# Attention and retrieval pieces start 6 to 8 half-steps later in the gather loop, and two late v half-steps land in u buffers

## Chip, core and metric

The kernel runs on one core of a Trainium2 chip. Its engines are TensorE (PE in the profile, its weight loads PEld), VectorE (DVE), ScalarE (ACT), GpSimd (POOL) and SyncE (SP), each with a program of its own, joined by semaphores. The metric is the device time of one execution in microseconds; three runs of the kernel before gave a median of 2193.57 us.

## Reference

One step of a one-layer decoder over 512 prompt tokens and 8 x 4 sample tokens, model width 1024, f32. An input projection feeds sparse attention (8 query heads with compressed, selected and sliding-window branches) and an mLSTM group; a projection and a normalisation give h; then comes the PEER layer, with which the change has to do:

```
q  = h @ w_pq                                # 8 heads x 2 halves x 128
ts, ti = top_k(q . sub_keys, 16)             # per half
fs, fpos = top_k(all 16 x 16 sums, 16)       # 16 experts a head
g  = softmax(fs);  u = u_tab[eidx];  v = v_tab[eidx]
a  = gelu(sum_d x*u)                         # 128 experts a token
y  = sum_k (g*a)[k] * v[k]
out = LayerNorm(ALPHA*h + y)
```

So each token reads 128 rows of u and 128 of v (4 KB each), at places that are known only when its retrieval is done.

## The kernel before

Tokens are worked in five tiles: four of 128 prompt tokens (t = 0 to 3) and one of the 32 sample tokens (t = 4). A first part, up to about 500 us, does the input projection, the mLSTM, attention, projection and retrieval for tiles 0 and 1 (of tile 1 the retrieval itself is still to come). Then the loop over half-steps begins, which is the rest of the program.

A half-step h is four expert slots of a tile: 32 half-steps a prompt tile (0 to 127) and 8 for the sample tile (128 to 135), `N_HALL` = 136. For each of them GpSimd issues four indirect DMAs that gather u rows and four that gather v rows, 128 rows of 4 KB each (0.52 MB a DMA, 2.10 MB for four). The ring `uv` has eight buffers of 2 x 1024 words a partition, one half for u, the other for v; `buf(h, r) = 4 * (h % 2) + r`, so u and v each have room for two half-steps. A v half-step comes `LAG_V` = 8 half-steps after its u. GpSimd's loop:

```
for h in range(N_STEP - 1):
    load_u(h + 1)          # waits until dots of half h-1 are done
    if h >= LAG_V: load_v(h - LAG_V)   # waits until half g-2 is multiplied
    load_chunk(...)        # cache pages, at hand-set half-steps
```

DVE multiplies each gathered u row with x and sums it (`dot_rows`, line 2077, which writes the product back into the u half). After eight half-steps ACT takes the gelu, DVE multiplies by the gates (`weigh_rows`), ACT spreads the weights into a block pattern (`spread_weights`), and TensorE multiplies it with the v rows (`add_half`, 16 matmul instructions, helper line 834), adding into two PSUM banks that hold a tile's y. The gather lines are 793 (u) and 804 (v).

All other work of the loop stands between these, in an order written out by hand. `AFTER[k]` is the half-step after which piece k runs on PE, ACT and DVE; each engine takes the pieces of half-step h in its program before its own share of that half-step. Pieces 0 to 48 (`K0` = 49) are attention of tiles 2 and 3, their projection, normalisation and the queries for their retrieval (`w_out`, `w_pq` come by SP's queue, behind semaphores that these pieces raise). Then come 16 compression steps of the sample's cache, three pieces each (8 for keys, 8 for values), 28 pieces of the sample's attention and 10 of its projection and queries. `R_AFTER[k]` gives the half-step for each of the 16 parts of a tile's retrieval on DVE (tiles 1 to 3; 7 parts for the sample): eight of top-16 on scores, one that builds sums, four of top-16 on the sums, two one-hot lookups of 2048 words a partition, and the gates. Before the gates, ACT takes an exponential (`gate_exp`, line 1463), for which it waits in its program until DVE is through the second lookup. A tile's retrieval must be over before GpSimd asks for its first u: half-steps 32, 64, 96 and 128. At half-steps 41, 73, 105 (`Y_AT`) a tile's y is complete: ACT copies it (line 1682) and DVE does the final normalisation, between its dots and its retrieval part of that half-step.

In program order, DVE does at half-step h: the pieces, dots of h+1, the final normalisation if due, the weights if h is 7 modulo 8, the retrieval parts. TensorE does the pieces and then `add_half(h - 9)`.

Of the kernel before, what the change touches and what calls it, by code (L numbers as in the profile page):

```python
# [14 lines left out]
D = 1024  # L15
KC = D // P
SEQ, DB, DT = 512, 8, 4
# [108 lines left out]
def program(nc, i, o):  # L126

    ctx = ExitStack()
    with ctx:
# [4 lines left out]
        def sem(name):  # L134
            return ctx.enter_context(nc.semaphore(name))
# [272 lines left out]
        uv = [p6.take(2 * D) for _ in range(NR)]  # L408
# [112 lines left out]
        s_free = sem("v_halves_multiplied")  # L521
        s_ur = [sem(f"expert_u_loaded{k}") for k in range(NR)]
        s_vr = [sem(f"expert_v_loaded{k}") for k in range(NR)]
        s_dot = sem("dots_done")
# [32 lines left out]
        def before_in_slot(n):  # L557

            earlier = [m for m in range(NC_P, n) if SLOT[m] == SLOT[n]]
            return earlier[-1] if earlier else None  # L560
# [11 lines left out]
        K0 = K_Q + 10  # L572
# [10 lines left out]
        N_HALL = N_HP + HALVES[PT]  # L583
# [6 lines left out]
        def half_slots(h):  # L590
            t = max(t for t in range(TILES) if H0[t] <= h)
            return t, 4 * (h - H0[t])

        def buf(h, r):
            return 4 * (h % 2) + r

        PER_R, PER_RS = 16, 7
        AFTER = list(range(K0))
        AFTER += [50 + 5 * st // 2 + (0, 0, 1)[k] for st in range(DB) for k in range(3)]
        AFTER += [70 + 2 * st + (0, 0, 1)[k] for st in range(DB) for k in range(3)]  # L600
        AFTER += [86]
        AFTER += [87 + k for k in (0, 0, 1, 2, 3, 4, 5, 5, 6, 7, 8, 9, 10, 11, 11, 12, 13, 14, 15, 16, 16, 17, 18, 19, 20, 21, 21, 22)]
        AFTER += [109 + k for k in (0, 2, 2, 3, 4, 5, 6, 7, 8, 8)]
        R_AFTER = [1 + 5 * k // 3 for k in range(PER_R)]
        R_AFTER += [43, 44, 45, 46, 47, 48, 49, 49, 50, 50, 51, 52, 53, 54, 55, 56]
        R_AFTER += [57 + k for k in range(PER_R)]
        R_AFTER += [118, 118, 119, 119, 120, 120, 121]
        assert len(AFTER) == N_PIECES and AFTER == sorted(AFTER) and AFTER[-1] < N_HP - 1
        assert len(R_AFTER) == (PT - 1) * PER_R + PER_RS and R_AFTER == sorted(R_AFTER)
        assert all(R_AFTER[PER_R * t - 1] < H0[t] - 1 for t in range(1, PT)) and R_AFTER[-1] < N_HP - 1  # L610

# [10 lines left out]
        def retrievals_at(h):  # L622

            return [k for k in range(len(R_AFTER)) if R_AFTER[k] == h]

# [121 lines left out]
        def rest_gpsimd(pool):  # L747
            pool.dma_start(pages, i["pages"]).then_inc(s_pg, 16)
            pool.wait_ge(s_ci, 1)
            pool.wait_ge(s_omix, 1)  # L750
            pool.wait_ge(s_p2w, P2W)
            pool.wait_ge(s_sc, 16)
            pool.wait_ge(s_kvo, 32)
            for v in range(2):
                rows16 = o[("p_kc", "p_vc")[v]].rearrange("(c k) (n d) -> c n k d", k=CS, n=NKV)
                dst16 = ring_p[v][0:PCH, :].rearrange("p (n k d) -> p n k d", n=NKV, k=CS)
                for kvh in range(NKV):
                    pool.dma_start(dst16[:, kvh], rows16[:, kvh]).then_inc(s_ga[v], 16)  # L758
            src = {("cmp", 0): "kcmp", ("cmp", 1): "vcmp", ("slc", 0): "kslc", ("slc", 1): "vslc"}

            def load_chunk(n):
                what, v, b = GA[n]
                last = before_in_slot(n)
                if last is None and SLOT[n] == 0:
                    pool.wait_ge(s_idx, PT)
                elif last is None:
                    pool.wait_ge(s_sf, 12)
                elif last < NCG:
                    pool.wait_ge(s_tp, chunk_freed[last])
                else:  # L770
                    pool.wait_ge(s_rel, last - NCG + 1)
                pool.indirect_dma_start(ring_s[SLOT[n]], None, i[src[(what, v)]],  # L772
                                        bass.IndirectOffsetOnAxis(cidx[:, b:b + 1], 0)).then_inc(s_ga[SLOT[n]], 16)


            issue = {}
            for n, used in USES.items():
                last = before_in_slot(n)
                if last is not None:
                    h = AFTER[USES[last]] + 2  # L780
                else:
                    h = (R_AFTER[3 * PER_R - 1] + 2, AFTER[K0 - 2] + 2, AFTER[K0 - 2] + 2)[SLOT[n]]
                assert h < AFTER[used], (n, h, AFTER[used])
                issue.setdefault(h, []).append(n)

            half_rows = i["uv"].rearrange("e (z d) -> (e z) d", z=2)

            def load_u(h):
                t, s0 = half_slots(h)
                if h >= 2:  # L790
                    pool.wait_ge(s_dot, h - 1)
                for r in range(4):
                    nc.gpsimd.indirect_dma_start(uv[buf(h, r)][:, 0:D], None, half_rows,  # L793
                                                 bass.IndirectOffsetOnAxis(eidx_u[:, t % 2, s0 + r:s0 + r + 1], 0))\
                        .then_inc(s_ur[buf(h, r)], 16)

            def load_v(g):

                t = half_slots(g)[0]
                if g >= 2:  # L800
                    pool.wait_ge(s_free, g - 1)
                for k in range(4):
                    c = 32 * ((g - H0[t]) // 8) + 8 * k + g % 8
                    nc.gpsimd.indirect_dma_start(uv[buf(g, k)][:, D:2 * D], None, half_rows,  # L804
                                                 bass.IndirectOffsetOnAxis(vidx_u[:, t % 3, c:c + 1], 0),
                                                 element_offset=D).then_inc(s_vr[buf(g, k)], 16)

            pool.wait_ge(s_cpv, 2)
            for z in range(2):
                nc.gpsimd.memset(spread_w[z], 0.0).then_inc(s_sz, 1)  # L810
            pool.wait_ge(s_qf, 8)
            pool.wait_ge(s_idx, 1)
            load_u(0)
            for h in range(N_STEP - 1):
                if h == 0:
                    pool.wait_ge(s_sf, 8)
                if h + 1 < N_HALL:
                    if h + 1 in H0:
                        pool.wait_ge(s_idx, H0.index(h + 1) + 1)
                    load_u(h + 1)  # L820
                if h >= LAG_V:
                    load_v(h - LAG_V)
                if h == 8 * (N_Q - 1) + 3:

                    pool.wait_ge(s_free, 8 * (N_Q - 2))
                    nc.gpsimd.memset(spread_w[(N_Q - 1) % 2], 0.0).then_inc(s_sz, 1)
                for n in issue.get(h, ()):
                    load_chunk(n)

        def rest_tensor(pe_eng):  # L830
            te = nc.tensor

            def mm(out, l, r, start=True, stop=True):
                return te.matmul(out, l, r, start=start, stop=stop)  # L834
# [205 lines left out]
            for nq in range(9):  # L1040
# [16 lines left out]
                if nq >= 1:  # L1057
# [4 lines left out]
                    for j in range(4):  # L1062
                        g = 4 * q4 + j
# [266 lines left out]
            def add_half(g):  # L1330

                t, n, j = half_slots(g)[0], g // 8, g % 8
                pe_eng.wait_ge(s_sw8, n + 1)
                if g in H0[:PT]:
                    for c2 in range(2):
                        mm(PB[c2][:, :], alpha_p, x_sb[:, t, c2 * 512:c2 * 512 + 512], True, False)
                for k in range(4):
                    pe_eng.wait_ge(s_vr[buf(g, k)], 16 * (g // 2 + 1))
                for c2 in range(2):
                    for k in range(4):  # L1340
                        c = 32 * (8 * k + j)
                        last = mm(PB[c2][q32[k], :], spread_w[n % 2][:, c:c + 32],
                                  uv[buf(g, k)][:, D + c2 * 512:D + c2 * 512 + 512],
                                  g == H0[PT], g + 1 in H0 or g + 1 == N_HALL)
                last.then_inc(s_free, 1)

# [2 lines left out]
            for h in range(N_STEP):  # L1349
                for _ in range(pieces_at(h)):  # L1350
                    next(todo)
                if h in Y_AT:
                    pe_eng.wait_ge(s_yc, Y_AT.index(h) + 1)
                if h > LAG_V:
                    add_half(h - LAG_V - 1)
# [1396 lines left out]
```

## Time and profile before

| | |
|---|---|
| median of three runs | 2193.57 us (2189.99 to 2197.04) |
| profiled execution | 2189.04 us; span from first to last instruction 2187.2 us |
| busy in the span | PE 1511.0 us (69%), DVE 1228.7 (56%), POOL 1180.3 (54%), ACT 348.8 (16%) |
| moved | 698.18 MB, mean 319 GB/s; 604.58 MB of it by GpSimd's queue |
| gathers of u and v | 544 each; 1035 ns and 1059 ns of GpSimd a gather |
| dots | 544 of 1225 ns on DVE |
| chain that ended last | POOL 33%, PE 26%, DMA 17%, issue 11%, DVE 10% |

The profile is of one execution. Its chain of the work that ended last alternates between GpSimd's gathers, their landing and TensorE; no engine is busy all the time. Shares are means over stages that differ, so the stretches have to be read one by one, by what is moved in each and by who waits for whom. Half-steps are told in a timeline by groups of four gathers of line 793 or 804. Idle time before a gather that is put down to "issue" is GpSimd's own time between two instructions, about 0.30 us.

### The profile page before, as it was taken

What the parts mean: (1) busy time and instruction counts of PE and PEld (TensorE: products, weight loads), DVE (VectorE), ACT (ScalarE), POOL (GpSimd) and SP (SyncE); (2) the same over time, 40 slices, a digit from 0 to 9 for tenths busy, and PEclk for the clock granted to TensorE, in tenths of its full rate; (3) what the DMA queues carried; (4) which work ended last, traced back from release to release, by engine and by line L of the source; (5) the groups of instructions that cost most, each with busy time, mean ns of one, the idle gap of its engine ahead of it and who ended that gap; (6) DMA issues with size and microseconds to landing.
All of it is one profiled execution on the core that took longest, in us unless ns stands there. A gap on an engine that the chain in (4) does not pass through costs nothing.

```text
span 2187.2 us, 21054 instructions
## 1 busy us (share of the span) xinstructions
PE 1511.0 (69%) x7484; PEld 878.8 (40%) x7484; DVE 1228.7 (56%) x2892; ACT 348.8 (16%) x751; POOL 1180.3 (54%) x1132
## 2 busy tenths in 40 slices
PE   7999988994756437487488776996676744733343
PEld 6544656692423112165355555764233321110000
DVE  3532772298978745545786677343444553475431
ACT  1221333121212100011011111110312400000000
POOL 0000000004677777776677776777577674677763
PEclk9999966995558668598798988998787977866656
DMA  4212772336899999999999998999999999999996
GB/s 142 78 55 84 46 273 88 127 116 232 293 406 371 356 373 409 403 397 404 399 374 380 410 412 318 399 411 409 356 409 410 411 412 408 403 393 399 409 355 236
DMA packets 203975, 698.18 MB, mean 319 GB/s; under 512 B 38176, under 2 KB 52192, under 8 KB 195360
## 3 DMA queue, kind: packets, MB, share of 16 engines
q0 software_dynamic: 161504, 604.58, 71.1%
q1 hardware_dynamic: 42368, 92.27, 12.9%
q8 instruction: 60, 0.98, 0.2%
q14 instruction: 43, 0.35, 0.0%
HBM read 690.38 MB, written 10.55 MB: 320 GB/s over the span
## 4 chain that ended last, share of the span: by engine, by line
POOL 33%; PE 26%; DMA 17%; issue 11%; DVE 10%; ACT 1%; SPq 1%; POOLq 0%; DVEq 0%; ACTq 0%
POOL arena L804 17%; PE bank L834 16%; POOL arena L793 15%; DMA arena<-in_uv,arena 11%; PE bank L2169 8%; DMA arena<-in_w_pq 3%; PE bank L846 2%; DVE arena L2077 2%; DVE arena L1812 1%; DMA arena<-in_kslc,arena 1%; DVE arena L1809 1%; POOL arena L772 1%; DMA arena<-in_kwin 1%; SPq L2144 1%; ACT arena L1364 1%
## 5 line engine op out<-in xcount | busy, mean ns | idle before, releaser
L834 PE MATMUL bank<-arena 128*32 128x512 f32 (+11 forms) x5682 | 1115.4, 540 | 475.2 <-DMA arena<-in_uv,arena 410.1
L2077 DVE CUSTOM_DVE_ANT_0 arena<-arena 128x1024 f32<-128x1024 f32 x544 | 657.5, 1225 | 596.9 <-DMA arena<-in_uv,arena 586.3
L834 PEld LDWEIGHTS bank<-arena 128*32 128x32 f32 (+3 forms) x5682 | 619.4, 168 | 925.3 <-issue 776.5
L804 POOL DMA_INDIRECT arena<-in_uv,arena x544 | 576.0, 1059 | 290.5 <-issue 166.8
L793 POOL DMA_INDIRECT arena<-in_uv,arena x544 | 563.3, 1035 | 305.2 <-issue 162.0
L2169 PE MATMUL bank<-arena 128*128 128x272 f32 (+7 forms) x960 | 256.2, 456 | 21.1 <-DMA arena<-in_xT 8.0
L846 PE MATMUL bank<-arena 128*128 128x128 f32 (+2 forms) x736 | 141.0, 337 | 158.3 <-ACT arena L1508 63.0
L2169 PEld LDWEIGHTS bank<-arena 128*128 128x128 f32 (+2 forms) x960 | 151.7, 185 | 121.9 <-issue 87.9
L846 PEld LDWEIGHTS bank<-arena 128*128 128x128 f32 (+2 forms) x736 | 100.0, 173 | 224.8 <-ACT arena L1508 71.5
L758 POOL DMA_DIRECT2D arena<-out_p_kc x2 | 1.4, 688 | 320.8 <-DMA out_s_C<-arena 320.8
L1364 ACT ACTIVATE arena<-bank 128x512 f32<-128x512 f32 (+6 forms) x230 | 113.8, 521 | 351.2 <-PE bank L846 251.5
L1675 ACT ACTIVATE arena<-arena 128x32 f32<-128x32 f32 x17 | 3.9, 230 | 401.5 <-DVE arena L2077 401.5
L1809 DVE MAX8 arena<-arena 128x8 f32<-128x128 f32 (+1 forms) x204 | 58.7, 330 | 14.1 <-ACT arena L1484 11.7
L1812 DVE FIND_INDEX8 arena<-arena 128x8 uint32<-128x128 f32 (+1 forms) x204 | 66.1, 330 | 0.0
L1790 DVE SCALAR_TENSOR_TENSOR arena<-arena,bank 128x512 f32<-128x512 f32 (+1 forms) x12 | 7.7, 680 | 80.5 <-PE bank L834 80.5
L2077 DVE DVE_READ_ACCUMULATOR2_ANT arena<- 128x1 f32 x544 | 44.9, 83 | 0.0
L1424 ACT ACTIVATE arena<-bank,arena 128x254 f32<-128x254 f32 x32 | 15.1, 471 | 176.8 <-PE bank L834 176.7
L1508 ACT ACTIVATE arena<-bank,arena 128x384 f32<-128x384 f32 (+1 forms) x32 | 20.3, 635 | 121.8 <-DVE arena L1915 121.8
L810 POOL MEMSET arena<- 128x1024 f32 x2 | 1.8, 951 | 61.8 <-PE bank L834 61.8
L1814 DVE MATCH_REPLACE8 arena<-arena 128x128 f32<-128x128 f32 (+1 forms) x102 | 32.7, 321 | 0.0
L2431 DVE TENSOR_SCALAR arena<-arena 128x512 f32<-128x512 f32 x8 | 4.4, 548 | 45.5 <-ACT arena L2321 45.5
L2533 DVE TENSOR_TENSOR arena<-bank,arena 128x512 f32<-128x512 f32 (+3 forms) x16 | 7.9, 492 | 38.2 <-PE bank L2169 37.8
(251 smaller groups left out, 711.5 us busy)
## 6 DMA issues: line engine op xcount, KB each, us to landing
arena<-in_w_pq SPq DMA_DIRECT2D x10, 2048.0 KB, 9.6
arena<-in_uv,arena POOLq DMA_INDIRECT x1088, 10.1
arena<-in_w_out SPq DMA_DIRECT2D x6, 2048.0 KB, 11.5
arena<-in_w_in SPq DMA_DIRECT2D x5, 2048.0 KB, 8.1
arena<-in_w SPq DMA_DIRECT2D x4, 2048.0 KB, 12.8
arena<-in_w_pq SPq DMA_DIRECT2D x8, 1024.0 KB, 18.5
arena<-in_subk SPq DMA_DIRECT2D x3, 1024.0 KB, 7.8
arena<-in_xT SPq DMA_DIRECT2D x2, 1088.0 KB, 7.7
```

The lines of the kernel that those rows point to most:

```text
L772: pool.indirect_dma_start(ring_s[SLOT[n]], None, i[src[(what, v)]], bass.IndirectOffsetOnAxis(cidx[:, b:b + 1], 0)).then_inc(s_ga[SLOT[n]] ...
L793: nc.gpsimd.indirect_dma_start(uv[buf(h, r)][:, 0:D], None, half_rows, bass.IndirectOffsetOnAxis(eidx_u[:, t % 2, s0 + r:s0 + r + 1], 0))\
L804: nc.gpsimd.indirect_dma_start(uv[buf(g, k)][:, D:2 * D], None, half_rows, bass.IndirectOffsetOnAxis(vidx_u[:, t % 3, c:c + 1], 0), elemen ...
L834: return te.matmul(out, l, r, start=start, stop=stop)
L846: return te.transpose(out, in_, ident[0:parts, 0:parts])
L1364: sc.activation(dst, src_of(PB[6 + n % 2]), ACT.Copy).then_inc(s_te, 1)
L1809: last = ve.max(vals[0:R, g, 8 * k:8 * k + 8], src[g])
L1812: last = ve.max_index(idx[0:R, g, 8 * k:8 * k + 8], vals[0:R, g, 8 * k:8 * k + 8], src[g])
L1814: last = ve.match_replace(src[g], vals[0:R, g, 0:8], src[g], NEG * 10)
L2077: last = ve.tensor_tensor_reduce(out=uv[b][:, 0:D], in0=uv[b][:, 0:D], in1=x_sb[:, t, :], scale=1.0, scalar=0.0, op0=ALU.mult, op1=ALU.add ...
L2144: sp.dma_start(zspad[:, c, :, 0:3], i["stconv"][c * P:(c + 1) * P, :].rearrange("p (b j) -> p b j", b=DB))\
L2169: return te.matmul(out, l, r, start=start, stop=stop)
```

## The change

Three lists and one buffer rule change; every instruction's work stays as it is.

- Pieces 0 to 48 run at half-steps 6 to 54 instead of 0 to 48, one a half-step as before.
- The first eight compression steps run from half-step 56 at 2 half-steps a step (before: from 50 at 2.5); the second eight from 72 instead of 70; all later pieces 2 half-steps later.
- Retrieval of tile 1: half-steps 8 to 28 (before 1 to 26); tile 2: 49 to 61 (43 to 56); tile 3: 62 to 73 (57 to 72); sample tile: 120 to 123 (118 to 121).
- The v rows of half-steps 132 and 133 (`V_IN_U`) land in the u halves of their ring buffers. GpSimd waits for the dots of half 134 and 135 there, and for v half-steps 134 and 135 it waits for half 130 and 131 to be multiplied, not 132 and 133. TensorE waits on the u buffers' semaphores for these two, and reads the rows from there.

```diff
+        V_IN_U = (N_HALL - 4, N_HALL - 3)
+        def v_part(g, k):
+            z = 0 if g in V_IN_U else D
+            return uv[buf(g, k)][:, z:z + D]
+        def v_loaded(g, k):
+            if g in V_IN_U:
+                return s_ur[buf(g, k)], 16 * (N_HALL // 2 + 1)
+            return s_vr[buf(g, k)], 16 * (g // 2 + (1 if g < N_HALL - 2 else 0))
-        AFTER = list(range(K0))
-        AFTER += [50 + 5 * st // 2 + (0, 0, 1)[k] for st in range(DB) for k in range(3)]
-        AFTER += [70 + 2 * st + (0, 0, 1)[k] for st in range(DB) for k in range(3)]
-        AFTER += [86]
...
+        U_ALONE = 6
+        AFTER = [U_ALONE + k for k in range(K0)]
+        AFTER += [56 + 2 * st + (0, 0, 1)[k] for st in range(DB) for k in range(3)]
+        AFTER += [72 + 2 * st + (0, 0, 1)[k] for st in range(DB) for k in range(3)]
+        AFTER += [88]
...
-        R_AFTER = [1 + 5 * k // 3 for k in range(PER_R)]
-        R_AFTER += [43, 44, 45, 46, 47, 48, 49, 49, 50, 50, 51, 52, 53, 54, 55, 56]
-        R_AFTER += [57 + k for k in range(PER_R)]
-        R_AFTER += [118, 118, 119, 119, 120, 120, 121]
+        R_AFTER = [U_ALONE + 2 + 4 * k // 3 for k in range(PER_R)]
+        R_AFTER += [49, 50, 51, 52, 53, 54, 54, 55, 55, 56, 56, 57, 58, 59, 60, 61]
+        R_AFTER += [62, 62, 63, 64, 65, 65, 66, 67, 68, 69, 70, 70, 71, 72, 73, 73]
+        R_AFTER += [120, 120, 121, 121, 122, 122, 123]
...
-                if g >= 2:
+                if g in V_IN_U:
+                    pool.wait_ge(s_dot, g + 3)
+                elif g > V_IN_U[1]:
+                    pool.wait_ge(s_free, g - 3)
+                elif g >= 2:
                     pool.wait_ge(s_free, g - 1)
...
-                    pe_eng.wait_ge(s_vr[buf(g, k)], 16 * (g // 2 + 1))
+                    pe_eng.wait_ge(*v_loaded(g, k))
```

In the sample's pieces after these (28 for attention, 10 for projection and queries) the lists start at 89 and 111 instead of 87 and 109, with the same steps.

## Rows read from the trace of the kernel before

**Rows 1.** Busy time by stretch: us, PE, PEld, DVE, ACT, POOL busy (x instructions), clock, DMA, GB/s.
```profile
501.00:574.00 73.00, 44.09 (x135) 29.32 (x135) 63.66 (x174) 17.19 (x42) 42.18 (x40) 0.50 0.79 272
574.00:797.00 223.00, 132.77 (x659) 61.29 (x657) 175.90 (x401) 37.83 (x85) 175.02 (x156) 0.68 0.98 366
1086.00:1203.00 117.00, 96.54 (x525) 68.75 (x525) 86.10 (x203) 16.38 (x32) 91.89 (x83) 0.90 0.98 375
1312.00:1380.00 68.00, 50.90 (x267) 38.07 (x266) 47.89 (x76) 14.07 (x25) 43.13 (x37) 0.85 0.85 328
1380.00:1520.00 140.00, 120.08 (x693) 85.95 (x691) 56.92 (x98) 17.68 (x37) 104.50 (x106) 0.96 1.02 410
1980.00:2075.00 95.00, 31.31 (x152) 6.15 (x144) 47.33 (x79) 1.24 (x5) 72.75 (x75) 0.67 1.02 408
```

**Rows 2.** The same for the dots' line alone: DVE busy (x), clock, DMA, GB/s.
```profile
501.00:574.00 73.00, 38.12 (x65) 0.50 0.79 272
```

**Rows 3.** Waits from 501 to 574 us: total, times, longest.
```profile
POOL arena L793 <- DVE arena L2077: 20.7, 8, 5.0
```

**Rows 4.** Timeline of GpSimd's gathers from 501 us: start, duration, in brackets idle before.
```profile
501.34 1.03 POOL L793 DMA_INDIRECT arena<-in_uv,arena  x1 [112.29 <-DVE arena L1884]
...
513.06 0.94 POOL L793 DMA_INDIRECT arena<-in_uv,arena  x1 [0.91 <-DVE arena L2077]
...
525.19 0.94 POOL L793 DMA_INDIRECT arena<-in_uv,arena  x1 [0.61 <-DVE arena L2077]
526.43 0.94 POOL L793 DMA_INDIRECT arena<-in_uv,arena  x1 [0.30 <-issue]
...
574.01 1.81 POOL L804 DMA_INDIRECT arena<-in_uv,arena  x1 [0.30 <-issue]
```

**Rows 5.** Timeline of DVE between two groups of dots.
```profile
524.84 0.48 DVE L1809 MAX8 arena<-arena 128x8 f32<-128x128 f32 x2
...
526.53 0.49 DVE L1809 MAX8 arena<-arena 128x8 f32<-128x128 f32 x2
...
529.94 1.23 DVE L2077 CUSTOM_DVE_ANT_0 arena<-arena 128x1024 f32<-128x1024 f32 x1
```

**Rows 6.** Timeline of GpSimd near 1323 us.
```profile
1323.08 2.63 POOL L804 DMA_INDIRECT arena<-in_uv,arena  x1 [0.30 <-issue]
```

**Rows 7.** Timeline of DVE from 1322 to 1367 us, one-hot step and normalisation.
```profile
1322.61 2.29 DVE L1862 TENSOR_TENSOR arena<-arena 128x2048 f32<-128x2048 f32 x1
...
1334.97 2.29 DVE L1862 TENSOR_TENSOR arena<-arena 128x2048 f32<-128x2048 f32 x1
...
1343.26 0.29 DVE L1877 TENSOR_TENSOR arena<-arena 128x128 f32<-128x128 f32 x1
...
1361.14 1.29 DVE L1794 BATCH_NORM_STATS2 arena<-arena 128x6 f32<-128x512 f32 x2 [5.36 <-ACT arena L1682]
...
1365.47 1.23 DVE L1803 TENSOR_TENSOR arena<-arena 128x1024 f32<-128x1024 f32 x1
```

**Rows 8.** Waits from 1312 to 1380 us.
```profile
ACT arena L1463 <- DVE arena L1877: 19.7, 1, 19.7
PE bank L846 <- ACT arena L1364: 17.1, 2, 16.8
DVE arena L1794 <- ACT arena L1682: 5.4, 1, 5.4
```

**Rows 9.** Timeline of GpSimd's last gathers.
```profile
2134.96 0.94 POOL L804 DMA_INDIRECT arena<-in_uv,arena  x1 [0.31 <-PE bank L834]
...
2144.92 0.94 POOL L804 DMA_INDIRECT arena<-in_uv,arena  x1 [5.30 <-PE bank L834]
...
2164.64 0.94 POOL L804 DMA_INDIRECT arena<-in_uv,arena  x1 [1.31 <-PE bank L834]
```

**Rows 10.** Timeline of TensorE's last half-steps.
```profile
2146.16 1.92 PE L834 MATMUL bank<-arena 128*32 128x512 f32 x16 [1.54 <-DMA arena<-in_uv,arena]
...
2174.17 2.82 PE L834 MATMUL bank<-arena 128*32 128x512 f32 x16 [2.35 <-DMA arena<-in_uv,arena]
```

More of the change, by code:

```diff
@@ L595, in buf @@
             return 4 * (h % 2) + r
-        PER_R, PER_RS = 16, 7
-        AFTER = list(range(K0))
-        AFTER += [50 + 5 * st // 2 + (0, 0, 1)[k] for st in range(DB) for k in range(3)]
-        AFTER += [70 + 2 * st + (0, 0, 1)[k] for st in range(DB) for k in range(3)]
-        AFTER += [86]
-        AFTER += [87 + k for k in (0, 0, 1, 2, 3, 4, 5, 5, 6, 7, 8, 9, 10, 11, 11, 12, 13, 14, 15, 16, 16, 17, 18, 19, 20, 21, 21, 22)]
-        AFTER += [109 + k for k in (0, 2, 2, 3, 4, 5, 6, 7, 8, 8)]
-        R_AFTER = [1 + 5 * k // 3 for k in range(PER_R)]
-        R_AFTER += [43, 44, 45, 46, 47, 48, 49, 49, 50, 50, 51, 52, 53, 54, 55, 56]
-        R_AFTER += [57 + k for k in range(PER_R)]
-        R_AFTER += [118, 118, 119, 119, 120, 120, 121]
+        V_IN_U = (N_HALL - 4, N_HALL - 3)
[6 more added lines that the diff above has]
+            return s_vr[buf(g, k)], 16 * (g // 2 + (1 if g < N_HALL - 2 else 0))
+        PER_R, PER_RS = 16, 7
+        U_ALONE = 6
[3 more added lines that the diff above has]
+        AFTER += [88]
+        AFTER += [89 + k for k in (0, 0, 1, 2, 3, 4, 5, 5, 6, 7, 8, 9, 10, 11, 11, 12, 13, 14, 15, 16, 16, 17, 18, 19, 20, 21, 21, 22)]
+        AFTER += [111 + k for k in (0, 2, 2, 3, 4, 5, 6, 7, 8, 8)]
+        R_AFTER = [U_ALONE + 2 + 4 * k // 3 for k in range(PER_R)]
+        R_AFTER += [49, 50, 51, 52, 53, 54, 54, 55, 55, 56, 56, 57, 58, 59, 60, 61]
+        R_AFTER += [62, 62, 63, 64, 65, 65, 66, 67, 68, 69, 70, 70, 71, 72, 73, 73]
+        R_AFTER += [120, 120, 121, 121, 122, 122, 123]
         assert len(AFTER) == N_PIECES and AFTER == sorted(AFTER) and AFTER[-1] < N_HP - 1
@@ L803, in load_v @@
                     c = 32 * ((g - H0[t]) // 8) + 8 * k + g % 8
-                    nc.gpsimd.indirect_dma_start(uv[buf(g, k)][:, D:2 * D], None, half_rows,
+                    nc.gpsimd.indirect_dma_start(v_part(g, k), None, half_rows,
                                                  bass.IndirectOffsetOnAxis(vidx_u[:, t % 3, c:c + 1], 0),
-                                                 element_offset=D).then_inc(s_vr[buf(g, k)], 16)
+                                                 element_offset=D).then_inc(v_loaded(g, k)[0], 16)
             pool.wait_ge(s_cpv, 2)
@@ L1342, in add_half @@
                         last = mm(PB[c2][q32[k], :], spread_w[n % 2][:, c:c + 32],
-                                  uv[buf(g, k)][:, D + c2 * 512:D + c2 * 512 + 512],
+                                  v_part(g, k)[:, c2 * 512:c2 * 512 + 512],
                                   g == H0[PT], g + 1 in H0 or g + 1 == N_HALL)
```

## Prediction

> **What bounds the kernel now.** I read the page first, then busy time by stretch, then the waits and timelines of single stretches. The retrieval loop fills the span from about 501 us to 2177 us, and in its quiet part it is a stream: both kinds of gather together move 408 GB/s at a DMA share of 1.02, while the vector engine (DVE) is half busy [rows 1]. GpSimd needs about as long to issue the gathers: in that stretch 75 of them take 72.75 us, 0.97 each [rows 1], and some 0.30 lies between two [rows 4], so eight are about 10.2 us, and eight gathers of 0.52 MB are 4.19 MB, which at 408 GB/s are 10.3 us. Neither has room to catch up, so a time in which nothing is issued is lost for good, unless transfers are queued behind it. I therefore looked for stretches that move less. There are five: the start (272 GB/s), the half-steps after it (366), 1086 to 1203 (375), 1312 to 1380 (328) [rows 1], and the tail, where GpSimd idles [rows 9].
>
> **The start, u halves alone.** Eight half-steps pass before the first v gather. u(0) is issued at 501.34 and that v gather at 574.01, 72.7 us later [rows 4]. GpSimd waits there for DVE, eight times, 20.7 us in all [rows 3]: u(h+2) may not overwrite its buffers before dots(h) are done. DVE is 63.7 of 73 us busy [rows 1], of which the dots are 38.1 [rows 2]; the other 25.5 us are attention scores and top-16 work, which stand in program order between the dots: dots of a half-step end at 524.84 and those of the next begin at 529.94 [rows 5]. The change takes these pieces out of half-steps 0 to 5. The price of a half-step without them stands in the same view, because the first pieces have little to do: u(0) to u(2) is 11.72 us, u(2) to u(4) 12.13 [rows 4]. From u(4) at 525.19 I count two more pairs of 12.0 to u(8) at 549.2, then u(9) and the v gather at one issue of four (5.0) each: 559.3. That is 14.7 us earlier. If attention's first piece at half-step 7 already costs a wait, it is 12.
>
> **Where that work goes.** About 22 of the 25.5 us of DVE work now stand in half-steps 8 to 34, beside both gather streams, and tile 1's retrieval is packed tighter: its 16 parts take 20 half-steps (8 to 28) instead of 25. From 574 to 797 DVE has 47.1 us idle [rows 1], so by room alone the cost is nothing. But gathers get longer beside a busy DVE: from 574 to 797 the 156 gathers take 175.0 us, 1.122 each, against 0.970 in the quiet stretch, 23.7 us more; and DVE is busy 79% of the time against 50%, 65 us more [rows 1]. That is 0.36 us of issue for each us of DVE, 8 us for the 22. The wide DVE instructions do much of it, and they run beside both streams before and after: a gather of 2.63 us [rows 6] lies on one of 2.29 us [rows 7]. The moved ones are narrow (two in 0.49 us, rows 5), and a gather issued at 526.43, beside them, takes 0.94 [rows 4]. So I take 4 between 0 and 8. The Trainium skill (SBUF — State Buffer, section "SBUF: two separate sides") says that GpSimd cannot write a gather's descriptors while DVE holds the port pair that the two share, and that it then stands still until the DVE instruction ends. The long gather agrees; taken for every moved instruction it would be the first rival below.
>
> **The tail.** The v halves of the ring hold two half-steps, so after the last u the v half-steps go in pairs: GpSimd issues v(131) from 2134.96, could go on at 2139.9, and waits for TensorE until 2144.92 for v(132), with 5.30 us idle; v(135) starts at 2164.64 [rows 9]. TensorE starts on v(131) at 2146.16 and on v(135) at 2174.17, ending at 2177.0 [rows 10]. With v(132) and v(133) in u buffers, whose dots are long done, GpSimd goes on at once: v(132) at 2139.9, v(133) at 2144.9, v(134) at 2149.9 (half 130 is free when v(132) goes out now, at 2144.9), v(135) at 2154.9 (half 131 too: TensorE's work on it starts at 2146.16). Issue is then no longer the bound but the transfers: v(131) is there at 2146.2, and four more halves at 5.1 us (2.10 MB at 408 GB/s) land at 2166.6; with the last half's 2.8 us of matmuls the end is near 2169.4. Gain 7.6 us, 8 at best; 3.6 if a half needs 6 us, and TensorE, at 2.8 us a half, keeps pace either way.
>
> **The middle.** All later pieces move by 2 to 6 half-steps, with their loads and waits; so the bytes and most patterns stay. Two things are new. The first eight compression steps take 2 half-steps each instead of 2.5. From 1086 to 1203, at 2.5, TensorE is 96.5 of 117 us busy and 375 GB/s flow; from 1380 to 1520, at 2, it is 120.1 of 140 with 410 GB/s, at a clock of 0.96 against 0.90 [rows 1]. So the pace of 2 can be held, here with retrieval on DVE beside it: 0 to 8 us, and I take 2. Then half-step 73. Before, ACT waits 19.7 us for the end of tile 3's one-hot step, and TensorE 16.8 for ACT's copies behind that wait [rows 8]; at 328 against 410 GB/s this costs 68 x 0.2 = 13.6 us [rows 1]. The step moves with its pieces, so that loss stays, but it now stands behind tile 1's final normalisation in the same half-step (1361.14 to 1366.70, 5.6 us in rows 7). Queued copies hide some: 0 to 6, I take 2. Tile 2's index is now ready at half-step 61 for a request at 63, not at 56; one half-step is enough, and I cost it at nothing; should DVE be a half-step late, u(64) waits up to 10 us.
>
> **Sum.** -14.7 + 4 - 7.6 + 2 + 2 = -14.3 us. The profiled execution took 2189.04 us (span 2187.2 and 1.84 around it), so 2174.7; the median of the runs, 2193.57, is 4.5 above it, and I forecast 2179 there. With each term at its best (-14.7, 0, -8, 0, 0) it is 2171; with the crowding, the compression and half-step 73 near their worst together some 2187. A measurement of this kernel tells a change from none at about 0.3%, 6.6 us.
>
> **Rivals.**
> 1. The stream is crowded out. If each of the 22 moved us adds to the issue as it did in the start, the crowding costs 22 and not 4: -14.3 + 18 = +3.7, 2197, no measurable change. For it: the gathers of 1.122 us and DVE at 79% from 574 to 797 [rows 1]. Against: the slow gathers come with wide instructions, and the moved ones are narrow. The rule cited above from the Trainium skill would give the same if every DVE instruction took the port. Chance 0.15.
> 2. Slower, through half-step 73. The normalisation must wait for TensorE's tile sum and ACT's copy; it waited 5.4 us before [rows 8]. If TensorE comes as late there as now, the wait and the 5.6 us of normalisation, 11 in all, precede the one-hot step (8.6 us, 1334.97 to 1343.55 in rows 7), and then ACT's wait, TensorE's copies and the u buffers are all late by 11 more; when also the transfers in flight run out, a second loss like the present 13.6 follows. That is +24.6 instead of +2, 2193.57 - 16.3 + 24.6 = 2202. It decides when half-step 73 costs over 23 us more than today. For it: ACT, DVE and TensorE wait on each other in program order. Against: a half-step of queued transfers. Chance 0.10.
> 3. The tail gives nothing, because transfers and not buffers set its pairs: -14.3 + 7.6 = -6.7, 2187, and with the crowding at 8 it is -2.7, 2191. Against it: GpSimd idles 5.30 us for TensorE [rows 9]. Chance 0.11.
>
> **How the numbers follow.** The forecast has 0.64, within 2171 to 2187. Faster by over 0.3% is that and over half of rival 3, 0.71; within 0.3% is most of rival 1 and the rest of 3, 0.17; slower is rival 2 and the worse end of 1, 0.12. The range, 2168 to 2194, leaves out rival 2, the worse half of rival 1 and what the forecast's own terms may have too small.
>
> **What would show it.** Right: the first v gather near 559; GpSimd's waits for DVE before it a few us instead of 20.7; about the same gap near half-step 73, two half-steps later; no wait for TensorE between the gathers of v(131) and v(135), and last matmuls some 7 us closer to the last u gather. The crowding would show as gathers well over 1.12 us on average, or GpSimd waiting for DVE between half-steps 8 and 34. The forecast is wrong if the first v gather comes early but the issue at half-step 34 is no earlier than now, or if ACT's wait for the one-hot step grows well over 19.7 us.

## The result and the profile after

The changed kernel is faster, and by more than forecast: a median of 2164.23 us (four runs, 2162.33 to 2173.1) against 2191.78 for the kernel before beside it, ratio 0.9882 [0.9845, 0.9918], 26 us. The forecast of 14.3 us less, a ratio of 0.9935, lies outside that interval, and 2164.23 lies under the forecast's range of 2168 to 2194. The profiled execution is the longest of the four, 2173.1 us, 15.9 under the one profiled before; what the others did differently no trace shows.

The stretches tell where the time went. First their rows for the kernel before, cut at the gathers of u(0), v(0), u(34), u(56), u(72), u(88), u(109), u(122), u(135) and the end of the last matmul; columns as in [rows 1].

```profile
501.34:574.01 72.67, 44.10 (x135) 29.32 (x135) 63.67 (x174) 17.20 (x42) 42.18 (x41) 0.50 0.80 273
574.01:852.65 278.64, 161.68 (x763) 71.24 (x761) 199.64 (x441) 42.75 (x94) 215.10 (x196) 0.68 0.99 375
852.65:1127.96 275.31, 184.43 (x916) 112.87 (x916) 169.94 (x407) 25.17 (x49) 190.28 (x181) 0.83 1.02 399
1127.96:1312.84 184.88, 147.19 (x795) 103.81 (x796) 131.34 (x342) 26.63 (x54) 140.87 (x135) 0.88 1.01 396
1312.84:1513.16 200.32, 167.28 (x938) 122.61 (x937) 102.36 (x168) 31.75 (x62) 143.33 (x137) 0.94 0.97 382
1513.16:1784.26 271.10, 178.07 (x1027) 89.27 (x1028) 132.35 (x250) 69.27 (x125) 184.81 (x181) 0.80 1.01 399
1784.26:1958.36 174.10, 91.89 (x405) 27.58 (x407) 84.56 (x178) 10.93 (x24) 109.87 (x104) 0.75 1.01 404
1958.36:2096.54 138.18, 46.34 (x220) 9.09 (x212) 73.98 (x132) 2.76 (x7) 106.63 (x105) 0.66 1.02 400
2096.54:2177.01 80.47, 36.27 (x176) 7.24 (x176) 11.78 (x21) 3.15 (x6) 41.77 (x44) 0.65 0.85 311
```

And the same stretches of the changed kernel:

```profile
504.39:568.89 64.50, 5.83 (x17) 3.75 (x18) 47.17 (x82) 3.73 (x8) 50.78 (x41) 0.50 0.90 311
568.89:841.98 273.09, 183.91 (x849) 87.33 (x848) 219.91 (x535) 51.47 (x121) 209.12 (x197) 0.68 0.98 375
841.98:1107.08 265.10, 163.49 (x768) 90.09 (x772) 138.02 (x286) 19.83 (x41) 188.93 (x176) 0.81 1.03 405
1107.08:1303.86 196.78, 164.81 (x892) 119.88 (x885) 146.98 (x404) 29.51 (x59) 148.94 (x137) 0.89 0.99 385
1303.86:1504.83 200.97, 172.35 (x973) 127.11 (x973) 116.31 (x226) 32.78 (x65) 141.34 (x138) 0.94 0.96 382
1504.83:1778.59 273.76, 192.01 (x1086) 98.73 (x1084) 133.90 (x253) 70.11 (x127) 183.56 (x181) 0.81 1.01 399
1778.59:1949.93 171.34, 88.06 (x392) 29.09 (x390) 74.33 (x128) 10.80 (x24) 107.60 (x105) 0.75 1.02 412
1949.93:2088.96 139.03, 50.98 (x224) 9.54 (x224) 83.56 (x179) 3.02 (x8) 107.16 (x105) 0.50 1.01 398
2088.96:2161.08 72.12, 35.49 (x176) 7.08 (x176) 11.68 (x21) 3.15 (x6) 42.47 (x44) 0.61 0.91 351
```

Where the moved pieces carry page loads with them, a stretch also carries other bytes; lengths alone mislead. The third stretch is 10.2 us shorter, but at 405 against 399 GB/s for fewer bytes. So I count, for each stretch, the time that its bytes do not fill at 410 GB/s, the rate of the full stream in [rows 1]: us x (1 - GB/s / 410). For the first row above it is 72.67 x (1 - 273/410) = 24.3. The table has this for every kernel that follows; "gate late" and "gate late again" are one kernel, run twice.

| from, to | before | changed | again | tail only | lists only | old front | half dots | no squeeze | tile 3 spread | gate late | gate late again | late 57 |
|---|---|---|---|---|---|---|---|---|---|---|---|---|
| u(0), v(0) | 24.3 | 15.6 | 15.7 | 25.3 | 13.8 | 25.4 | 6.6 | 16.4 | 16.0 | 17.0 | 16.4 | 15.5 |
| v(0), u(34) | 23.8 | 23.3 | 22.6 | 22.4 | 21.8 | 21.7 | 19.8 | 22.6 | 21.9 | 20.5 | 24.8 | 19.1 |
| u(34), u(56) | 7.4 | 3.2 | 3.2 | 8.0 | 3.2 | 3.8 | 3.2 | 3.2 | 3.2 | 3.2 | 3.2 | 3.2 |
| u(56), u(72) | 6.3 | 12.0 | 12.3 | 5.0 | 11.6 | 16.4 | 11.2 | 13.9 | 11.0 | 12.2 | 10.6 | 7.9 |
| u(72), u(88) | 13.7 | 13.7 | 15.3 | 12.6 | 13.9 | 14.1 | 15.7 | 11.2 | 9.8 | 3.7 | 4.2 | 4.8 |
| u(88), u(109) | 7.3 | 7.3 | 6.6 | 6.6 | 8.0 | 4.6 | 6.6 | 5.9 | 10.0 | 4.6 | 6.6 | 11.5 |
| u(109), u(122) | 2.5 | -0.8 | -0.8 | 2.6 | -0.8 | -0.8 | -0.8 | 0.4 | -0.4 | -0.8 | -0.8 | -0.8 |
| u(122), u(135) | 3.4 | 4.1 | 3.8 | 3.0 | 3.4 | 4.4 | 4.1 | 15.4 | 2.3 | 4.8 | 3.4 | 4.5 |
| u(135), end | 19.4 | 10.4 | 11.1 | 11.1 | 18.7 | 10.3 | 10.3 | 10.8 | 11.8 | 10.6 | 10.9 | 10.8 |
| sum | 108.1 | 88.8 | 89.7 | 96.5 | 93.4 | 99.9 | 76.7 | 99.8 | 85.7 | 75.7 | 79.3 | 76.4 |

The sum fell by 19.3 us. The part ahead of the loop, which the change does not touch, was 3.1 us longer in this execution (u(0) at 504.39, before at 501.34), and 19.3 - 3.1 = 16.2 is the 15.9 between the two spans within the rounding of GB/s. A GB/s is worth about 0.7 us in the longest stretch, and the row v(0) to u(34) of the kernels with the new front, which differ little there, reads 19.1 to 24.8, so a difference under some 6 us between two cells of that row carries nothing, and in the other rows one under some 3 us.

**The start.** The waits from u(0) to v(0), which answer to [rows 3]:

```profile
POOL arena L807 <- DVE arena L2095: 2.1, 2, 1.4
```

GpSimd waits 2.1 us for DVE instead of 20.7, as forecast, yet the v gather goes out 64.5 us after u(0), not 58.0 (559.3 less 501.34). The missing 6.5 us are in the gathers themselves. Their line in that stretch (us, POOL busy, clock, DMA, GB/s):

```profile
504.40:569.00 64.60, 50.76 (x40) 0.50 0.90 310
```

That is 1.27 us a gather; the 40 before took 42.18 us, 1.055 each. The stretch adds up: 18.6 us less of waiting, 8.6 us more in the gathers and 1.8 us more in the gaps between them make it 8.2 us shorter, 64.5 against 72.7. The timeline of GpSimd shows which gathers are long:

```profile
560.63 0.94 POOL L807 DMA_INDIRECT arena<-in_uv,arena  x1 [0.30 <-issue]
561.88 0.94 POOL L807 DMA_INDIRECT arena<-in_uv,arena  x1 [0.30 <-issue]
563.12 1.82 POOL L807 DMA_INDIRECT arena<-in_uv,arena  x1 [0.30 <-issue]
565.25 1.99 POOL L807 DMA_INDIRECT arena<-in_uv,arena  x1 [0.30 <-issue]
```

and that of DVE what runs beside them:

```profile
560.68 0.30 DVE L1931 TENSOR_TENSOR bank<-bank,arena 128x128 f32<-128x128 f32 x1
...
561.79 0.30 DVE L1931 TENSOR_TENSOR bank<-bank,arena 128x128 f32<-128x128 f32 x1
...
562.90 1.23 DVE L2095 CUSTOM_DVE_ANT_0 arena<-arena 128x1024 f32<-128x1024 f32 x1
...
564.05 1.22 DVE L2095 CUSTOM_DVE_ANT_0 arena<-arena 128x1024 f32<-128x1024 f32 x1
...
565.20 1.22 DVE L2095 CUSTOM_DVE_ANT_0 arena<-arena 128x1024 f32<-128x1024 f32 x1
```

Beside attention's narrow instructions a gather takes 0.94 us, beside dots 1.82 and 1.99. What counts is the dot that is running when the gather starts: the gather of 563.12 ends at 564.94, 0.81 us after the end of the dot of 562.90 (564.13), and the one of 565.25 ends at 567.24, 0.82 after the end of the dot of 565.20. A second dot that begins meanwhile (564.05) adds nothing. In the whole stretch every gather of over 1.03 us ends 0.80 to 0.82 us after the dot beside which it started. Before, 11 of the 40 gathers started while a dot ran, and together they took 4.5 us more than 0.94 each; now 33 do, and they take 13.0 more. The other gathers take 0.93 to 1.03 us in both kernels.

**Half-step 73.** The waits from 1330 to 1400 us, which answer to [rows 8]:

```profile
PE bank L864 <- ACT arena L1382: 22.2, 2, 21.9
...
POOL arena L822 <- PE bank L852: 16.5, 1, 16.5
ACT arena L1476 <- DVE arena L1814: 16.0, 1, 16.0
ACT arena L1481 <- DVE arena L1895: 11.0, 1, 11.0
```

ACT now waits first for the final normalisation (line 1476) and then, 1.6 us later, for the lookup (1481), and TensorE 21.9 us for ACT's copies behind both, against 16.8. The stretch loses no more than before: 13.7 from u(72) to u(88).

**The tail.** GpSimd's last gathers, answering to [rows 9]; each line is the first gather of a group of four, of v(130), v(131), v(132) and v(135):

```profile
2122.92 0.94 POOL L822 DMA_INDIRECT arena<-in_uv,arena  x1 [3.82 <-PE bank L852]
...
2128.37 0.94 POOL L822 DMA_INDIRECT arena<-in_uv,arena  x1 [0.79 <-PE bank L852]
...
2133.34 0.94 POOL L822 DMA_INDIRECT arena<-in_uv,arena  x1 [0.30 <-issue]
...
2148.26 0.94 POOL L822 DMA_INDIRECT arena<-in_uv,arena  x1 [0.30 <-issue]
```

And TensorE's last half-steps, answering to [rows 10]:

```profile
2143.83 2.90 PE L852 MATMUL bank<-arena 128*32 128x512 f32 x16 [3.15 <-DMA arena<-in_uv,arena]
2148.95 3.64 PE L852 MATMUL bank<-arena 128*32 128x512 f32 x16 [2.22 <-DMA arena<-in_uv,arena]
...
2159.12 1.92 PE L852 MATMUL bank<-arena 128*32 128x512 f32 x16 [1.42 <-DMA arena<-in_uv,arena]
```

From v(131) on GpSimd issues without a wait, v(135) 19.9 us after v(131) as worked out, and TensorE now waits only for transfers: it starts at 2143.83, 2148.95, 2154.07 and 2159.12 us, 5.1 us apart. From the gather of v(131) to the end it was 42.0 us and is 32.7; 34.4 was forecast.

### The profile page after: what moved, and what is told of

Read it like the earlier page. It is cut to its first block, busy times and chain, and to the rows that moved or that the text cites. A ratio compares the mean times of both kernels' runs of the same rounds, so it can differ in the third digit from the quotient of the medians.

```text
span 2171.3 us, 21050 instructions
## 1 busy us (share of the span) xinstructions
PE 1517.5 (70%) x7484; PEld 885.2 (41%) x7484; DVE 1230.9 (57%) x2892; ACT 344.9 (16%) x748; POOL 1185.3 (55%) x1132
## 4 chain that ended last, share of the span: by engine, by line
POOL 34%; PE 25%; DMA 16%; issue 12%; DVE 11%; ACT 1%; SPq 1%; POOLq 0%; DVEq 0%; ACTq 0%
POOL arena L822 18%; POOL arena L807 15%; PE bank L852 14%; DMA arena<-in_uv,arena 12%; PE bank L2187 8%; PE bank L864 2%; DVE arena L2095 2%; DMA arena<-in_w_pq 2%; DVE arena L1830 1%; POOL arena L786 1%; DVE arena L1827 1%; DMA arena<-in_kwin 1%; SPq L2162 1%; DVE arena L1882 1%; DVE arena L1883 1%
## 5 line engine op out<-in xcount | busy, mean ns | idle before, releaser
L852 PEld LDWEIGHTS bank<-arena 128*128 128x128 f32 (+3 forms) x5682 | 623.3, 169 | 873.7 <-issue 705.9
L1681 ACT ACTIVATE arena<-arena 32x32 f32<-32x32 f32 x64 | 16.2, 253 | 106.8 <-DVE arena L2107 106.2
## 6 DMA issues: line engine op xcount, KB each, us to landing
arena<-in_w_pq SPq DMA_DIRECT2D x10, 2048.0 KB, 10.4
arena<-in_w_out SPq DMA_DIRECT2D x6, 2048.0 KB, 11.2
arena<-in_w SPq DMA_DIRECT2D x4, 2048.0 KB, 12.5
```

## The experiments

Ratios are to the kernel before, run beside each, with 95% intervals; the us behind one is that ratio on 2188 us.

**The changed kernel again**, no edit.

> The changed kernel itself, once more, for a second profile and more times. Theory A (the profiled execution of the changed kernel, 2173.1 us, was a slow one of its kind; the step that varies is the stretch in which TensorE works through the compression steps at a pace of two half-steps, at a lower granted clock): a profile at 2162 to 2166 us shows less lost between 1068 and 1203 us than 375 GB/s, and the same start and tail. Rival B (executions vary evenly along the loop): any 10 us between two profiles are spread over all stretches.

Measured: 2170.3 us (5 runs) against 2187.6 (15 runs), 0.9904 [0.9888, 0.9921], 21 us less; the ledger gives 18.4. So the gain is real and larger than 14.3. By this interval it is 17 to 25 us; the two medians alone are 17.3 apart, and the 26 us of the first comparison, 18 to 34 by its interval, agree with it. The expectation's own question stays unanswered: the profiled execution was again the longest of its set, 2174.94 us, so no profile at 2162 to 2166 us was seen.

**The tail alone**: the buffer rule of the change, the lists of before. Its edit on the kernel before:

```diff
+        V_IN_U = (N_HALL - 4, N_HALL - 3)
...
+                if g in V_IN_U:
+                    pool.wait_ge(s_dot, g + 3)
+                elif g > V_IN_U[1]:
+                    pool.wait_ge(s_free, g - 3)
+                elif g >= 2:
```

> All lists of the kernel before, only v half-steps 132 and 133 in u halves. From the two profiles: issue of v(131) to the last matmul was 42.0 us and is 32.7, so theory A expects 9 us less than before (ratio 0.996). The rival of the prediction (transfers set the pairs) expects 0 to 3.

Measured: 2179.65 us, 0.9964 [0.9952, 0.9976], 7.9 us less; its last row loses 11.1 us instead of 19.4. The tail gives what was forecast (7.6), within an interval of 5.3 to 10.5 us, and rival 3 falls.

**The lists alone**: the new lists, the buffer rule of before. Its edit on the changed kernel, as all that follow:

```diff
-        V_IN_U = (N_HALL - 4, N_HALL - 3)
...
-                if g in V_IN_U:
-                    pool.wait_ge(s_dot, g + 3)
-                elif g > V_IN_U[1]:
-                    pool.wait_ge(s_free, g - 3)
-                elif g >= 2:
+                if g >= 2:
```

> The new lists, without the u halves for the last v. If the parts add up, 27.5 us less 9 for the tail: 18 us faster than before (ratio 0.992). The forecast's own terms without the tail gave 6.7 us (0.997).

Measured: 2176.19 us, 0.9947 [0.9932, 0.9961], 11.6 us less. The expected 18 is outside that interval (9 to 15 us): it had taken the whole as 27.5 us, from the first comparison's medians. With 7.9 from the tail the 11.6 make 19.5: against the 21 of the second comparison the two parts add up to the whole within the intervals. The tail row stays at 18.7.

**The old front**: pieces 0 to 48 and tile 1's retrieval at their old half-steps, all later lists new; the first page loads stay at half-step 55, as in the changed kernel.

```diff
-        AFTER = [U_ALONE + k for k in range(K0)]
+        AFTER = list(range(K0))
-        R_AFTER = [U_ALONE + 2 + 4 * k // 3 for k in range(PER_R)]
+        R_AFTER = [1 + 5 * k // 3 for k in range(PER_R)]
...
-                    h = (R_AFTER[3 * PER_R - 1] + 2, AFTER[K0 - 2] + 2, AFTER[K0 - 2] + 2)[SLOT[n]]
+                    h = (R_AFTER[3 * PER_R - 1] + 2, 55, 55)[SLOT[n]]
```

> The changed kernel, with attention, projection, queries (pieces 0 to 48) and tile 1's retrieval at their old half-steps, and the first chunk load still at 55; all from half-step 49 on and the tail as changed. Theory A (the time won while u streams alone stays to the end, and nothing is given back): 13 to 15 us slower than the changed kernel. Rival B (it is swallowed at half-step 56 or 73, where the loop waits anyway): 0 to 4 slower. Rival C of the prediction (crowding): no slower or even faster.

Measured: 2179.89 us, 0.9961 [0.9947, 0.9976]. Against 0.9904 the front shift is worth 0.57%, 12.5 us. That is just under theory A's 13 to 15 and far from rivals B and C. In the ledger 9.8 of it are the start (25.4 against 15.6), and the shift gives nothing back from v(0) to u(34): the old front reads 21.7 there, the new one 23.3 and 22.6, inside the scatter of that row. A further 4.4 us stand in u(56) to u(72) (16.4 against 12.0), where the lists are the same; no run explains them.

**Half dots**: the dots of half-steps 0 to 9 sum over 512 of the 1024 columns; half of each of these sums is left out.

```diff
+        w = D // 2 if h < 10 else D
```

> The changed kernel, with dots of half-steps 0 to 9 over 512 of 1024 columns only (half of each sum is left out there). In the changed kernel the 40 gathers of u alone take 50.8 us, 1.27 each, and the stretch 64.5 us. Theory A (a dot holds up a gather that is being issued): with half the DVE time the gathers fall to about 1.0 to 1.1 us, and the stretch to about 56 to 59 us. Rival B (gathers are long there for another reason, such as a full DMA queue): they stay near 1.27, and the stretch near 62 to 65.

Measured: 2159.58 us (one run). The gather line in the start's stretch:

```profile
502.90:557.40 54.50, 38.38 (x40) 0.50 0.95 360
```

0.96 us a gather instead of 1.27, and the stretch is 54.5 us long and loses 6.6; both are better than theory A's 1.0 to 1.1 and 56 to 59. Every gather and every byte is the same; only the dots beside them are shorter, 0.69 us instead of 1.23, and 7 gathers start while one runs, not 33. The dots make the gathers long, so this is what the start's term missed.

**No squeeze**: the first eight compression steps at 2.5 half-steps a step again, all later pieces 4 half-steps later. The retrieval lists of tiles 2 and 3 move with it: tile 2's ends at 62, tile 3's takes one part a half-step from 63 to 78.

```diff
-        AFTER += [56 + 2 * st + (0, 0, 1)[k] for st in range(DB) for k in range(3)]
-        AFTER += [72 + 2 * st + (0, 0, 1)[k] for st in range(DB) for k in range(3)]
+        AFTER += [56 + 5 * st // 2 + (0, 0, 1)[k] for st in range(DB) for k in range(3)]
+        AFTER += [76 + 2 * st + (0, 0, 1)[k] for st in range(DB) for k in range(3)]
...
-        R_AFTER += [62, 62, 63, 64, 65, 65, 66, 67, 68, 69, 70, 70, 71, 72, 73, 73]
-        R_AFTER += [120, 120, 121, 121, 122, 122, 123]
+        R_AFTER += [63 + k for k in range(PER_R)]
+        R_AFTER += [124, 124, 125, 125, 125, 126, 126]
```

> The changed kernel, with the first eight compression steps at 2.5 half-steps each again (56 to 74), all later pieces 4 half-steps later, tile 3's retrieval one part a half-step (63 to 78), the sample's at 124 to 126. Time not covered by bytes at 410 GB/s, from u(49) to u(72), was 9.5 us before and is 14.1 and 14.5 in two profiles of the changed kernel. Theory A (the pace of 2 costs it): back to about 9.5 there, while the late sample retrieval may cost up to 10 at half-step 128. Rival B (the first chunk's load and the one-hot step cost it, wherever they stand): 14 stays.

Measured: 2178.01 us, 0.9948 [0.993, 0.9965], slower than the changed kernel. Its row u(56) to u(72) loses 13.9, no less than the 12.0 with the tight pace. What it lost in all is elsewhere, in u(122) to u(135), 15.4 against 4.1: the sample's retrieval came too late for u(128). GpSimd's waits there show it, beside 15.2 us in three waits for TensorE (0.6 in the changed kernel), whose pieces are later as well:

```profile
POOL arena L807 <- DVE arena L1902: 12.3, 1, 12.3
```

So the slower pace does not bring the loss down, although the run moves retrieval parts as well, and it shows by accident that a retrieval a few half-steps too late costs GpSimd a wait of 12.3 us.

**Tile 3 spread**: tile 3's retrieval one part a half-step, 62 to 77, so that its lookups no longer stand beside the normalisation. Nothing is left out, but by the kernel's memory layout the later lookups write where the sample's compressed values already lie, and the sample's output changes.

```diff
-        R_AFTER += [62, 62, 63, 64, 65, 65, 66, 67, 68, 69, 70, 70, 71, 72, 73, 73]
+        R_AFTER += [62 + k for k in range(PER_R)]
```

> The changed kernel, with tile 3's retrieval at one part a half-step (62 to 77): the one-hot steps at 75 and 76, away from tile 1's normalisation at 73. Theory A (the loss of 14 to 16 us between u(72) and u(79) is ACT waiting in its program for the end of the second one-hot step): the loss moves to half-steps 76 to 80 and keeps its size, total within 3 us of the changed kernel. Rival B (the normalisation at 73 makes it): the loss between u(72) and u(83) falls by 5 or more.

Measured: 2163.75 us, 0.9894 [0.9868, 0.9919], no difference from 0.9904 that can be told. The row u(72) to u(88) falls from 13.7 and 15.3 to 9.8, but u(88) to u(109) rises from 7.3 and 6.6 to 10.0, so most of the loss has stayed or moved on, as theory A says. ACT's wait for the lookup is still there, 16.3 us and three half-steps later. Normalisation and lookup in one half-step cost little together.

**Gate late**: ACT takes the gate exponential one retrieval part later in its program; for tile 3 the last part moves from half-step 73 to 74, so that the exponential does too.

```diff
-        R_AFTER += [62, 62, 63, 64, 65, 65, 66, 67, 68, 69, 70, 70, 71, 72, 73, 73]
+        R_AFTER += [62, 62, 63, 64, 65, 65, 66, 67, 68, 69, 70, 70, 71, 72, 73, 74]
...
-                    if k - PER_R * (t - 1) == (PER_R if t < PT else PER_RS) - 2:
+                    if k - PER_R * (t - 1) == (PER_R if t < PT else PER_RS) - 1:
```

> The changed kernel, with ACT's exponential for a tile's gates one retrieval part later in ACT's program (tile 1 at half-step 28 and not 26, tile 2 at 61 and not 60, tile 3 at 74 and not 73, where its last part goes as well). Theory A (ACT's wait in program order, 19 us at tile 2 and 11 to 20 at tile 3, holds up the copies that TensorE needs): the wait is gone, the loss between u(72) and u(79) falls from 14 to 16 us to under 6, and the kernel is 8 to 14 us faster than the changed one. Rival B (DVE's own 2048-word instructions, which hold up dots and gathers, are the loss): nothing or under 3 us.

Measured: 2157.03 us, 0.9857 [0.9833, 0.988]. The row u(72) to u(88) falls from 13.7 to 3.7; here it is, with 402 GB/s instead of 382:

```profile
1299.14:1489.67 190.53, 172.35 (x974) 127.22 (x973) 114.97 (x220) 34.06 (x66) 146.70 (x138) 0.97 1.01 402
```

ACT's timeline shows why. In the changed kernel:

```profile
1350.09 0.29 ACT L1476 ACTIVATE arena<-arena 128x1 f32<-128x1 f32 x1 [16.04 <-DVE arena L1814]
...
1362.67 0.31 ACT L1481 ACTIVATE arena<-arena 128x128 f32<-128x128 f32 x1 [10.99 <-DVE arena L1895]
...
1364.66 1.08 ACT L1382 ACTIVATE arena<-bank 128x512 f32<-128x512 f32 x2
```

and with the gate late:

```profile
1344.34 0.29 ACT L1476 ACTIVATE arena<-arena 128x1 f32<-128x1 f32 x1 [16.04 <-DVE arena L1814]
...
1346.32 1.08 ACT L1382 ACTIVATE arena<-bank 128x512 f32<-128x512 f32 x2
...
1356.91 0.31 ACT L1481 ACTIVATE arena<-arena 128x128 f32<-128x128 f32 x1 [6.04 <-DVE arena L1895]
```

The copies that TensorE needs (line 1382) came 14.6 us after ACT's part of the normalisation (1476) and now come 2.0 us after it; the exponential (1481) waits behind them, where it holds up no copy. TensorE's longest wait for them, in the waits from 1330 to 1400 us, falls from 21.9 to 9.3 us:

```profile
PE bank L864 <- ACT arena L1382: 9.8, 3, 9.3
```

**Gate late again**, the same kernel in another comparison.

> The kernel with the gates' exponential one part later, again, on the chip of the run beside it. If its gain is one of the program and not of a chip, the ratio to the kernel before is again within 0.983 to 0.988.

Measured: 2159.01 us, 0.9875 [0.9856, 0.9895]; the row loses 4.2. Twice, then, the gate edit takes 10 us out of that stretch. By the ratios it is worth 6 to 10 us on top of the change (8 to 14 was expected), across comparisons whose intervals partly touch. The edit moves tile 2's exponential as well, for which ACT waits 19.0 us in the changed kernel and 10.9 here, and the row u(56) to u(72) hardly changes (12.0 and 12.3 against 12.2 and 10.6). TensorE waits at most 4.0 us for ACT's copies there, against 21.9 at half-step 73, so the length of ACT's wait alone does not tell what it costs.

**Late 57**: gate late, with compression and all pieces after it one half-step later (57, 73, 89, 90, 112; the sample's retrieval with them), so that TensorE no longer arrives ahead of the first page of the cache.

```diff
-        AFTER += [56 + 2 * st + (0, 0, 1)[k] for st in range(DB) for k in range(3)]
+        AFTER += [57 + 2 * st + (0, 0, 1)[k] for st in range(DB) for k in range(3)]
...
```

> The kernel with the gates' exponential one part later, with all pieces from the first compression step on one half-step later as well (from 57), so that the first cache chunk, issued at half-step 55, has two half-steps to land instead of one. In three profiles with the step at 56, TensorE waits some 9.8 us for that chunk and 7.1 to 7.2 us are not covered by bytes between u(58) and u(60); before the change 2.9 was lost at the same place. Theory A (this wait is the loss that I had set down to the pace of 2): under 3 us are lost there, and the kernel is 3 to 6 us faster than the one with 56. Rival B (the loss has another cause, such as the two chunk gathers themselves or the one-hot step near by): 7 stays, no faster.

Measured: 2157.64 us, 0.9864 [0.9845, 0.9884], no faster than gate late. TensorE's timeline of the changed kernel at the first compression step:

```profile
1128.68 3.81 PE L864 MATMUL bank<-arena 128*128 128x128 f32 x16 [9.83 <-issue]
```

and in this kernel:

```profile
1125.02 3.31 PE L864 MATMUL bank<-arena 128*128 128x128 f32 x16
```

The 9.8 us wait is gone and the row u(56) to u(72) falls to 7.9 from 12.2 and 10.6, but u(88) to u(109) rises to 11.5 from 4.6 and 6.6 with the gate late alone. The place was right, the total was not: what was won at the first page was lost again later. Which of the shifted pieces brings it back was not tried.

## Why the prediction was right and wrong

The kernel gained more than forecast because two costs that the sum set against the gain did not come: the crowding, +4, measured -0.5, and half-step 73, +2, whose stretch measured 0.0 and whose joined row -3.3. The largest gain, the start, was over-estimated by 6.0 us, which hid over half of these 9.8: that the sum missed by no more is luck.

By the prediction's steps, forecast against the ledger (changed, and again in brackets):

| step | forecast | measured |
|---|---|---|
| start, u(0) to v(0) | -14.7 | -8.7 (-8.6) |
| crowding, v(0) to u(34) | +4 | -0.5 (-1.2) |
| compression, u(34) to u(72) | +2 | +1.5 (+1.8) |
| half-step 73, u(72) to u(122) | +2 | -3.3 (-2.4) |
| not in the sum, u(122) to u(135) | 0 | +0.7 (+0.4) |
| tail | -7.6 | -9.0 (-8.3) |
| sum | -14.3 | -19.3 (-18.4) |

Rows are joined here where the shift carries work over a boundary: the compression steps began at half-step 50 and now begin at 56, so the 4.2 us gained before u(56) and the 5.7 lost after it are one thing.

**Right:** the sign, the places and the mechanism of the tail, and half of the start's. GpSimd's waits for DVE fell from 20.7 to 2.1 us; the tail went as worked out, gather by gather, and by the tail's own run (7.9 us). (A slip in it: with 6 us a half its gain would be 4.0, not 3.6.)

**Right by luck, the compression:** +2 was taken for the pace of 2 and +1.5 measured, but no squeeze does not point to the pace. A part of the loss is TensorE's wait for the first page: late 57 takes it out, and the row falls from 12.2 and 10.6 to 7.9. The kernel before has such a wait too, 9.45 us, so what the pace itself costs stays open.

**Wrong, the start:** -14.7 was forecast, -8.7 measured; the term charged a gather in the cleared half-steps too little. The price of an undisturbed half-step, 11.72 and 12.13 us a pair, was read at u(0) to u(4), before and among the first dots, where 4 of the 16 gathers took over 1.03 us. In the changed kernel the four pairs from u(0) to u(8) take 12.2, 12.8, 12.4 and 13.8 us. The last two half-steps, u(8) and u(9), were priced at bare issue, 5.0 us each, and take 6.40 and 7.01: half of the 6.5 us by which v(0) was late. Once no pieces stand between them, a dot is running when most gathers start (33 of 40), and a gather takes 1.27 us. Half dots shows the cause.

The Trainium skill (SBUF — State Buffer, section "SBUF: two separate sides") says that DVE and GpSimd share a port pair, that a DVE instruction with two SBUF inputs holds it against a GpSimd operation that reads SBUF, and that the one that comes second stands still until the other ends. The trace agrees: a dot has two inputs in SBUF, and a gather that starts while one runs is held until 0.80 to 0.82 us after its end, while gathers beside instructions on PSUM take 0.94. That a gather's issue is such an operation the section does not say, and no run here shows the port itself.

**Wrong, the crowding:** +4 was taken, nothing was lost. From v(0) to u(34) DVE is busier than before (219.91 of 273 us against 199.64 of 279), and yet the gathers are no longer, 209.12 / 197 = 1.062 us against 215.10 / 196 = 1.097. The slope of 0.36 us of issue for each us of DVE, read between a busy and a quiet stretch, charged the moved narrow instructions for what dots and wide lookups do. The changed kernel's timeline shows it gather by gather: of 196 from v(0) to u(34), the 93 that start beside a dot or a wide instruction with two inputs take together 24.8 us more than 0.94 each (before: 95 and 30.9), and the other 103, beside narrow instructions or none, take 0.93 to 0.99 us. In the ledger that row averages 22.6 us over the three kernels with the old front and 21.8 over the nine with the new. Rival 1, a whole us of issue for each us moved, falls by the old front too.

**Wrong, half-step 73:** +2 was taken for the normalisation ahead of the lookup. That delay is there (TensorE waits 21.9 instead of 16.8 us), but the stretch itself loses 13.7 as before, and rival 2's 24.6 did not come. The 3.3 that the joined row gains stand in u(109) to u(122), also in the old front, hence from the later lists; no run takes them apart. What the prediction did not see is that most of the loss was one instruction's place in ACT's program: it called the 13.6 us a loss that "stays", and gate late removes 10 of it.

**What stays open.** The ledger explains 18 to 19 us; the ratios say 21 and 26, the second comparison's medians 17. u(0), ahead of which nothing is changed, came between 496.29 and 504.79 us in the profiled executions, and the changed kernel's first four runs spread over 11 us; no trace here shows what differs. Converting a sum from one profiled execution to a median by the 4.5 us between them, as the prediction did, rests on such scatter.

## What to carry to other kernels

A price read from a quiet stretch is not the price of that work once the gaps around it close: ask which instructions will lie beside each issue then, and go by the kind of instruction that runs as the issue starts, not by an engine's busy share. Where bytes bound the kernel, the time that a stretch's bytes do not fill is a ledger that can be added up over shifts, as stretch lengths can't. And look at each wait of a helper engine that works in program order for what stands behind it, not for its length: moving the gate exponential behind copies that TensorE needs gave the best version here, 0.9857 [0.9833, 0.988] and 0.9875 [0.9856, 0.9895], while taking out the wait for the first page only moved the loss.

## What the runs showed of the hardware

The issue of a gather of 128 rows of 4 KB takes GpSimd 0.94 us alone or beside narrow DVE instructions (0.96 on average over the start with half dots). A gather that starts while a dot of 1024 columns runs is held until some 0.81 us after that dot's end, so it takes up to 1.99 us; 33 of the 40 gathers in the changed kernel's start do so, and the mean of the 40 is 1.27. In that stretch the issue and not the stream is then the bound: 310 GB/s against 360 with the shorter dots. The lookups' multiplications of 2048 words, which also have two inputs in SBUF, do the same: the gather at 1323.08 [rows 6] ends 0.81 us after the one of 1322.61 [rows 7] has ended. The gather of 1328.35 in the kernel before starts beside the sum over 2048 words at 1327.27, which reads one input, and takes 0.94.
